# A top-4 router with tokens on partitions throughout, and a first gather for one expert

**Profiler page.** The page is one execution under the profiler, slowest core; times in us unless marked ns, Lnnn a source line. Parts: engine busy times, 40 slices in busy tenths (PEclk is TensorE's granted clock), DMA queues, the critical chain, the costliest instruction groups (busy, mean ns, idle before and its releaser), DMA issues.

```text
span 1173.8 us, 12271 instructions
## 1 busy us (share of the span) xinstructions
PE 1111.9 (95%) x5262; PEld 546.1 (47%) x5263; DVE 304.1 (26%) x575; ACT 190.9 (16%) x346; POOL 20.6 (2%) x45
## 2 busy tenths in 40 slices
PE   9999999999999999999998899999989999989997
PEld 6777676444444443333333333444334343433356
DVE  3155742312221231112111221122112111212135
ACT  3152151111111111111111111111111111101133
POOL 3003000000000000000000000000000000000000
PEclk9999999999999999999999999999999999999999
DMA  9463799899999999999999999999999999999941
GB/s 240 126 167 86 230 313 391 314 422 411 425 412 429 427 428 428 428 428 427 427 427 435 428 428 430 428 428 430 428 430 429 430 432 430 429 430 422 427 198 42
DMA packets 77904, 437.90 MB, mean 373 GB/s; under 512 B 6220, under 2 KB 54616, under 8 KB 56856
## 3 DMA queue, kind: packets, MB, share of 16 engines
q1 hardware_dynamic: 74224, 434.01, 90.3%
q10 hardware_dynamic: 3304, 2.55, 0.8%
q0 software_dynamic: 320, 0.53, 0.2%
HBM read 432.35 MB, written 4.72 MB: 372 GB/s over the span
## 4 chain that ended last, share of the span: by engine, by line
PE 57%; DMA 42%; ACT 1%; issue 0%; DVE 0%; DVEq 0%
PE ps L1093 55%; DMA ring<-in_w_gu 29%; DMA ring<-in_w_dn 7%; DMA late_pair<-in_w_dn 2%; DMA ring<-in_w_ple_gate 2%; PE ps L1558 1%; DMA tok<-in_x_prompt 0%; PE ps L1114 0%; PE ps L1393 0%; PE ps L1720 0%; PE ps L1595 0%; PE ps L1207 0%; PE ps L1194 0%; ACT aT L956 0%; ACT tok L1074 0%
## 5 line engine op out<-in xcount | busy, mean ns | idle before, releaser
L1093 PE MATMUL ps<-ring,aT 128*64 128x512 f32 x976 | 218.8, 602 | 14.8 <-DMA ring<-in_w_gu 13.4
L1093 PE MATMUL ps<-ring,s 128*64 128x512 f32 x912 | 203.7, 599 | 15.5 <-DMA ring<-in_w_gu 15.5
L1093 PE MATMUL ps<-ring,wst 128*64 128x512 f32 x768 | 172.7, 595 | 15.5 <-DMA ring<-in_w_dn 15.5
L2093 DVE TENSOR_SCALAR wst<-ps 128x512 f32<-128x512 f32 x32 | 22.1, 692 | 459.4 <-PE ps L1093 459.4
L1093 PEld LDWEIGHTS ps<-ring,aT 128*64 128x64 f32 x976 | 69.6, 138 | 151.7 <-issue 130.0
L1093 PEld LDWEIGHTS ps<-ring,s 128*64 128x64 f32 x912 | 63.5, 138 | 144.1 <-issue 118.5
L1093 PEld LDWEIGHTS ps<-ring,wst 128*64 128x64 f32 x768 | 55.1, 137 | 125.2 <-issue 111.9
L1093 PE MATMUL ps<-aT,wst 128*128 128x288 f32 x384 | 97.6, 410 | 0.0
L989 ACT ACTIVATE wst<-wst 128x512 f32<-128x512 f32 x32 | 20.2, 630 | 472.5 <-DVE wst L2093 472.5
L1093 PE MATMUL ps<-sel,tok 128*128 128x256 f32 (+1 forms) x432 | 93.4, 358 | 0.0
L1093 PEld LDWEIGHTS ps<-aT,wst 128*128 128x128 f32 x384 | 71.6, 190 | 21.6 <-issue 1.2
(11 more groups left out here) (271 smaller groups left out, 696.9 us busy)
## 6 DMA issues: line engine op xcount, KB each, us to landing
ring<-in_w_gu SPq DMA_DIRECT2D x30, 4096.0 KB, 22.0
ring<-in_w_gu SPq DMA_DIRECT2D x58, 2048.0 KB, 22.1
ring<-in_w_dn SPq DMA_DIRECT2D x47, 2048.0 KB, 26.6
late_pair<-in_w_dn SPq DMA_DIRECT2D x15, 2048.0 KB, 26.7
late_pair<-in_w_gu SPq DMA_DIRECT2D x9, 2048.0 KB, 18.1
wst<-in_w_in SPq DMA_DIRECT2D x28, 512.0 KB, 4.0
ring<-in_w_ple_gate SPq DMA_DIRECT2D x4, 1024.0 KB, 26.5
ring<-in_state_hgrn SPq DMA_DIRECT2D x4, 512.0 KB, 6.1
```

The lines of the kernel that those rows point to most:

```text
L1093: return pe.matmul(o, lhsT, rhs, start=start, stop=stop, skip_group_check=True)
L2093: dve.tensor_scalar(gbuf, ps[:, gu_bank(e, 0), :], SWIGLU_LIMIT, None, ALU.min).then_inc(gate_ready, 1)
```

**Timings so far.**

| What | Value |
|---|---|
| Median of three runs | 1174.98 us |
| Profiled execution, its own time | 1175.96 us |
| Its span, granted TensorE clock | 1173.8 us, 0.992 of full speed |
| TensorE busy | 1111.9 us (95%) |
| VectorE busy, ScalarE busy | 304.1 us (26%), 190.9 us (16%) |
| Read from HBM | 432.35 MB, 372 GB/s over the span |
| Chain that ended last | TensorE 57%, DMA 42% |

**Computes.**

```python
h = h + o                                   # after the mixers
xt = rms_norm(h, g_ffn)                     # T = 288 tokens, D = 1024
logits = xt @ w_router + b_router           # 32 experts
top_v, top_i = lax.top_k(logits, 4)
gates = jax.nn.softmax(top_v, axis=-1)
...
gu = xblk @ w_gu[e] + b_gu[e]               # per expert, rows of its own tokens
gate, up = jnp.split(gu, 2, axis=-1)
gate = jnp.minimum(gate, 7.0)
up = jnp.clip(up, -7.0, 7.0)
hid = (up + 1.0) * (gate * jax.nn.sigmoid(gate * 1.702))
y = hid @ w_dn[e] + b_dn[e]
out = sum over a token's four experts of gate_e * y
```

**Modification.** The router logits are formed with tokens on partitions (the chunk of aT is the stationary operand), three matmuls a chunk; the sums of squares are added up on VectorE for chunks 0 to 6 and reduced by matmuls with one output column per token tile, so that the reciprocal norm comes out as a column. The fixed turns of logits and norms are gone. The top four are struck out of the logits by match-and-replace, membership is where that changed something, and the gates are exponentials of all logits masked by membership. The first gather is for expert 0 alone (64 columns a matmul instead of 128); three more gathers (expert 0's second half, expert 1's halves) follow chunks 1, 2 and 4 of expert 0. Expert 0's gate/up product lies in banks 4 and 5, so its bias products wait for less; expert 2's bias is put in by TensorE (eight instructions) instead of VectorE.

```diff
-        SUM_BANK = (7, 0, 7)
+        SUM_BANK = (7, 4, 7)
...
-        XN_BANK = (2, 6, 4)
+        XN_BANK = (2, 6, 0)
...
         def gu_bank(e, b):
-            return (XG_BANK if e == 1 else 0) + b
+            return (4, XG_BANK)[e] + b if e < 2 else b
...
-            inv_rms(1)
-            act.wait_ge(rc_done, 1)
-            act.copy(rcol[:, 0:TT], ps[:, 0, 0:TT * P:P]).then_inc(rc_copied, 1)
-            act.copy(rcol[0:S, TT:NT], ps[0:S, 0, TT * P:TT * P + 1]).then_inc(rc_copied, 1)
-            act.wait_ge(rc_copied, 2)
-            for t, (t0, n) in enumerate(tiles):
+            act.wait_ge(ss_ready, 2)
+            for t, n in ((slice(0, TT), P), (slice(TT, NT), 2 * S)):
+                lk.add(act.activation(rcol[0:n, t], ps[0:n, SUM_BANK[1], t], ACT.Ln,
+                                      bias=eps[0:n, 0:1], scale=1.0 / D))
+            lk.wait()
+            act.activation(rcol[:], rcol[:], ACT.Exp, scale=-0.5).then_inc(rinv_ready, 1)
+            act.wait_ge(rinv_ready, 2)
...
+            act.activation(odds[:, :, 0:E], odds[:, :, 0:E], ACT.Exp).then_inc(pk_exp, 1)
...
+            def token_sums(c, first):
+                for p0, (t0, n), t in [(0, tiles[t], t) for t in range(NT)] + [(S, tiles[TT], TT)]:
+                    ins = mm(ps[p0:p0 + n, SUM_BANK[1], t:t + 1], squares[:, c, t0:t0 + n], ones[:, 0:1],
+                             first and t == 0, not first)
+                return ins
             def stream_chunk(c):
-                pe.wait_ge(sq_ready, SQ0 + c + 1)
                 pe.wait_ge(xg_ready, c + 1)
-                ins = mm(ps[E:2 * E, SUM_BANK[1], 0:T], ones[:, 0:E], squares[:, c, :], c == 0, c == KD - 1)
                 if c == KD - 1:
-                    ins.then_inc(ss_ready, 1)
-                ins = mm(ps[0:E, 1, 0:T], w_rt[:, c, :], aT[:, c, :], c == 0, c == KD - 1)
+                    pe.wait_ge(row_summed, 1)
+                    token_sums(0, True)
+                    pe.wait_ge(sq_ready, SQ0 + KD)
+                    token_sums(KD - 1, False).then_inc(ss_ready, 1)
+                for t, (t0, n) in enumerate(tiles):
+                    ins = mm(ps[0:n, 1, t * E:(t + 1) * E], aT[:, c, t0:t0 + n], w_rt[:, c, :], c == 0 and t == 0, c == KD - 1)
                 if c == KD - 1:
                     ins.then_inc(lg_done, 1)
...
-                    for t in range(TT):
+                    for t in range(NT):
...
-            pe.wait_ge(h_ready, KD)
-            for c in range(KD // 2):
-                rows_chunk(c, TT)
-            pe.wait_ge(lgs_ready, 1)
-            for t, (t0, n) in enumerate(tiles):
-                ins = pe.transpose(ps[0:n, 1, t * E:(t + 1) * E], lgs[:, t0:t0 + n], ident[0:E, 0:E])
-            ins.then_inc(lg_done, 1)
-            pe.wait_ge(rinv_ready, 2)
-            for t, (t0, n) in enumerate(tiles):
-                ins = pe.transpose(ps[0:n, 0, t * P:t * P + E], rinv[0:E, t0:t0 + n], ident[0:E, 0:E])
-            ins.then_inc(rc_done, 1)
-            for c in range(KD // 2, KD):
-                ins = rows_chunk(c, TT)
-            ins.then_inc(xn_done, 1)
-            def add_bias():
+            def add_bias(base):
                 for b, half in ((0, 0), (1, 1), (0, 1), (1, 0)):
                     r = slice(half * SLOTS, (half + 1) * SLOTS)
-                    mm(ps[r, b, :], ehot[r], bgu[r, b * BANK:(b + 1) * BANK], True, False)
+                    mm(ps[r, base + b, :], ehot[r], bgu[r, b * BANK:(b + 1) * BANK], True, False)
             pe.wait_ge(bgu_loaded, 16 * 4)
-            pe.wait_ge(lgs_ready, 2)
-            pe.wait_ge(rc_copied, 2)
+            pe.wait_ge(h_ready, KD)
+            pe.wait_ge(rinv_ready, 2)
             pe.wait_ge(bias_ready, 1)
-            add_bias()
+            add_bias(gu_bank(0, 0))
             pe.wait_ge(xn_copied, 1)
-            keep_busy(XN_BANK[0], 3)
...
-            def gather_first(i):
-                if i == 1:
+            def count_tokens():
+                for s, (_, m) in enumerate(tiles):
+                    ins = mm(ps[0:1, COUNT_BANK, 0:E], ones[0:m, 0:1], memb[0:m, s, :], s == 0, s == NT - 1)
+                ins.then_inc(rank_done, 1)
+            def gather_first(e, i):
+                if e == 0 and i == 1:
                     pe.wait_ge(cnt_ready, 1)
-                w = HALF_Q * SLOTS
+                if e:
+                    pe.wait_ge(xs_copied, i + 1)
                 for t in range(NT):
-                    pe.wait_ge(sel_ready, t + 1)
+                    pe.wait_ge(sel_ready, NT + 1 if e else t + 1)
+                    if e == 0 and i == 0 and t == TT:
+                        count_tokens()
+                        pe.wait_ge(xn_copied, NT)
+                        pe.wait_ge(tok_zeroed, 2)
+                        pe.wait_ge(rows_zeroed, 1)
                     for c in range(4):
-                        ins = mm(ps[:, XG_BANK + i, c * w:(c + 1) * w], tok[:, t, (4 * i + c) * P:(4 * i + c + 1) * P],
-                                 sel[:, t, 0:HALF_Q].rearrange("p x s -> p (x s)"), t == 0 and c == 0, t == NT - 1)
+                        x0 = (4 * e + c) * SLOTS
+                        ins = mm(ps[:, XG_BANK + i, x0:x0 + SLOTS], tok[:, t, (4 * i + c) * P:(4 * i + c + 1) * P],
+                                 sel[:, t, e, :], e == 0 and t == 0 and c == 0, t == NT - 1)
                 ins.then_inc(xg_done, 1)
...
                 if e and c == 0:
                     pe.wait_ge(bias_ready, 1 + 2 * e)
+                    if e == HALF_Q:
+                        add_bias(gu_bank(e, 0))
...
-            gather_first(0)
+            gather_first(0, 0)
             for e in range(E):
                 g, j = e // QUAD, e % QUAD
                 for c in range(KD):
                     gate_up(e, c)
                     if e == QUAD and c in (1, 3):
                         gather_chunk(1, 6 + c // 2)
-                    if e == 0 and c == 1:
-                        gather_first(1)
+                    if e == 0 and c in (1, 2, 4):
+                        gather_first(*{1: (0, 1), 2: (1, 0), 4: (1, 1)}[c])
...
+                if e == HALF_Q:
+                    dve.tensor_copy(ehot[:], pick[:, e:e + 1].to_broadcast([P, SLOTS])).then_inc(bias_ready, 2)
+                    return
...
+                if 1 <= c < KD - 1:
+                    dve.wait_ge(sq_ready, SQ0 + c + 1)
+                    ins = dve.tensor_tensor(squares[:, 0, :], squares[:, 0, :], squares[:, c, :], ALU.add)
+                    if c < KD - 2:
+                        lk.add(ins)
+                        lk.wait()
+                    else:
+                        ins.then_inc(row_summed, 1)
...
+            dve.wait_ge(rinv_ready, 2)
...
             lk.wait()
-            dve.nop().then_inc(lgs_ready, 1)
-            for t, (t0, n) in enumerate(tiles):
-                lk.add(dve.max(top8[0:n, t, :], logit[0:n, t, :]))
-            lk.wait()
-            for t, (t0, n) in enumerate(tiles):
-                lk.add(dve.max_index(idx8[0:n, t, :], top8[0:n, t, :], logit[0:n, t, :]))
-            dve.tensor_tensor(pk[:], top8[:, :, 0:TOPK], top8[:, :, 0:1].to_broadcast([P, NT, TOPK]), ALU.subtract) \
+            for t in range(NT):
+                lk.add(dve.max(top8[:, t, 0:8], logit[:, t, 0:E]))
+            lk.wait()
+            for t in range(NT):
+                first = top8[:, t, :].rearrange("p (a b) -> p a b", a=2)[:, :, 0:TOPK]
+                lk.add(dve.match_replace(taken[:, t, :], first, logit[:, t, :], -NEVER))
+            lk.wait()
+            dve.tensor_tensor(memb[:], taken[:, :, 0:E], logit[:, :, 0:E], ALU.not_equal).then_inc(memb_ready, 1)
+            dve.tensor_tensor(odds[:, :, 0:E], logit[:, :, 0:E], top8[:, :, 0:1].to_broadcast([P, NT, E]), ALU.subtract) \
                 .then_inc(pk_ready, 1)
...
-            lk.add(dve.tensor_scalar(idxf[:], idx8[:, :, 0:TOPK], 1.0, None, ALU.add))
-            lk.wait()
-            lk.add(dve.tensor_tensor(onehot.rearrange("p t k e -> p (t k) e"),
-                                     iota1[:, 0:E].unsqueeze(1).to_broadcast([P, NT * TOPK, E]),
-                                     idxf[:].rearrange("p t k -> p (t k)").unsqueeze(2).to_broadcast([P, NT * TOPK, E]), ALU.is_equal))
-            lk.wait()
-            lk.add(dve.tensor_tensor(gated[:, :, 0:2, :], onehot[:, :, 0:2, :], onehot[:, :, 2:4, :], ALU.add))
-            lk.wait()
...
-                dve.tensor_tensor(sel[:, t, 0:HALF_Q], iota1[:, 0:SLOTS].unsqueeze(1).to_broadcast([P, HALF_Q, SLOTS]),
-                                  rankp[:, t, 0:HALF_Q].unsqueeze(2).to_broadcast([P, HALF_Q, SLOTS]),
+                dve.tensor_tensor(sel[:, t, 0, :], iota1[:, 0:SLOTS], rankp[:, t, 0:1].to_broadcast([P, SLOTS]),
                                   ALU.is_equal).then_inc(sel_ready, 1)
...
+            dve.tensor_tensor(sel[:, :, 1, :], iota1[:, 0:SLOTS].unsqueeze(1).to_broadcast([P, NT, SLOTS]),
```

(136 more changed lines are left out.)

9 lines of the change are left out of this document (removed).

**Forecast.** The prediction took the weight stream, started by TensorE's slot releases up to about 288 us, as the bound. Costs of 6.4 us less 2.3 gave +4.1, about one perhaps swallowed: 1178.2 us, range 1175.0 to 1180.2.

**Effect.** Slower: a run takes 0.8% more time than it did.

The change makes the kernel slower: 1184.9 us median (1183.16 to 1186.11) against 1174.71 us before (1174.2 to 1176.13), a ratio of 1.008 (95% interval 1.007 to 1.0091), so about 10 us. The profiled execution took 1185.19 us, its span is 1183.1 us (before: 1175.96 and 1173.8 us).

The account below looks back on a forecast made before the run.

Parts of the forecast that it names:

- expert 2's bias: Behind the start of expert 0's product: expert 2's bias products on TensorE were to cost +1.9 us.
- the last point at which the stream runs short: At 286 to 288 us (share 0.92): TensorE's slot releases up to there count, and the shift is carried to the end.
- the router was to bring expert 0's product forward by 2.3 us: Ahead of expert 0's product, which started at 211.64 us: it was to start some 2.3 us earlier.
- The products of the chunks ahead: Ahead of the router's end: rows and logits of three token tiles were to make these chunks about 0.9 us slower.
- The membership: Ready at 206.28 us before: a replacing pass and one comparison were to bring it about 1.1 us earlier.
- The bias products were to move: Ahead of expert 0's product: 1.93 us of bias products were to go before the membership, into TensorE's waiting time.
- The first gather was to shrink: Ahead of expert 0's product: with 64 columns it was to go from 2.94 us to an estimated 2.5 us.
- Wrong by size: the gathers: Behind expert 0's start: three gathers of 2.5 us instead of one of 2.94 us were to cost +4.5 us.
- the load queue was to swallow about a microsecond: Between TensorE's delay and the kernel's end: the queue's spare depth might take about one of the +4.1 us.
- A rival that fell: At expert 0's first chunks: gathers hold back slots and restart the stream late; moving them was to save 3 to 6 us.

**Why the prediction had the direction right and the size wrong.**

**The main cause.** The change makes the kernel about 10 us slower because it gives TensorE more work in the stretch in which the stream of weights waits for the slots that TensorE gives back. From 200 to 300 us that stream moved 343 GB/s in the changed kernel and 383 before, 4.0 MB less. From 300 us on it ran at full share in both (1.00 to 1.01 up to 1100 us, 428 GB/s on average), and at that rate 4.0 MB are 9.3 us, an estimate that meets what the span is longer. By stages the change adds 7.4 us between expert 0's and expert 3's products (72.48 to 79.87 us) and 2.7 us from the late output projections to expert 0's product (32.70 to 35.39 us); the front, which the change hardly touches, happened to be 0.9 us shorter in that execution. The largest part is the gathers, the matmuls that pick out an expert's token rows: with nothing changed but four gathers of 64 columns in place of two of 128, the old kernel took 1180.58 us beside 1174.87, and 5.89 us more from expert 0 to expert 3.

**Right: the direction, and which engine counts.** The prediction argued that the time follows TensorE's work ahead of the last point at which the stream runs short, about 288 us. It read that point from one stretch of 2 us with a share of 0.92; over 280 to 300 us the share was 1.00. That the stream runs full from about there on is right all the same. With the pair gathered together again in the changed kernel, the stage shrank by 5.89 us; with expert 2's bias put back on VectorE as well it was back at 72.48 us, exactly that of before, 1.5 us less again (the prediction had 1.9 us; the eight instructions took 1.93 us, but the kernel before idled some 0.3 us in that place).

**Wrong, the step that failed: the router was to bring expert 0's product forward by 2.3 us; it delayed it.** In the changed kernel that product started 1.8 us later. With the router and the new banks alone, all gathers and expert 2's bias as before, the kernel took 1179.09 us beside 1175.65, and the way from the late projections to expert 0's product 3.1 us more than before. That step had four terms, which as written add up to 2.6 us and not 2.3:

- The products of the chunks ahead were given +0.9 us; they took 2.2 us more (21.78 to 23.97 us). Each chunk is now stationary three times for the logits and three times for the rows: four chunks' logits took 2.93 us in 24 instructions, where the logits and sums of four chunks had run side by side in 2.1 us, and the rows of the third token tile, which had stood behind the last chunk, came on top.
- The membership was given 1.1 us and came about 1.4 us earlier, counted from the last chunk's sums (5.56 us before, 4.18 after). But the ranks began 2.1 us behind it (206.20 to 208.30 us), because TensorE was still at expert 0's bias products. A shorter chain on VectorE gives nothing when the engine that it serves is not waiting.
- The bias products were to move into time in which TensorE waits. There was too little: before, TensorE had idled 0.54 us ahead of them and spent 0.77 us behind them on fill-in products (205.71 to 206.48 us), which the change drops. In the changed kernel it did not idle at all between the last chunk and the first gather's copy. The bias products grew from 1.93 to 3.04 us, since the granted clock fell to 0.5 behind the sums of squares, which now have one output column. With 128-column sums in the router part the clock stayed at 1.00, and the way to expert 0 was 1.1 us shorter, still 2.0 us longer than before.
- The first gather was to shrink to 2.5 us; with 24 instructions of 64 columns it takes 2.89 us on the old router.

**Wrong by size: the gathers.** The prediction had +4.5 us, from 2.5 us for a gather of 64 columns, a spacing of 0.103 us read off six other instructions. Six were too few to read it from: the twenty around them, of 64 and of 128 columns in turn, were spaced by 0.114 us (151.63 to 153.91 us). A gather of 64 columns takes as long as one of 128: 24 weight loads of 128 columns, spaced by 2.82 us / 24 = 0.118 us. The Trainium skill, page "TensorE: Matmul & The Clock Gate", section "LDWEIGHTS (loading the stationary operand)", says that a weight load's time goes with the columns of the stationary operand; by its formula 128 columns are 107 ns, an estimate from that page. The trace agrees in that, with a figure 7% higher: the 24 loads of a gather take 2.75 us, 0.115 us each, with 64 moving columns and with 128. Splitting a gather along the moving side therefore doubles its cost: two gathers more at 2.82 us are 5.6 us, and 5.9 us were measured.

**Wrong: the load queue was to swallow about a microsecond.** It swallowed nothing that shows. Expert 3's product started 9.19 us later, TensorE's first wait for weights came 9.19 us later, and the span was 9.3 us longer.

**A rival that fell.** The stream of weights is visibly thinner in the changed kernel (DMA share 0.74 in 220 to 240 us against 0.95), and one could blame the place of the gathers, between the chunks that free its first slots. With expert 1's two gathers moved behind chunk 5, the second slot was free 3 us earlier, and the kernel took 1183.86 us, one to two microseconds less than the changed kernel: the pause of the stream only moved. The thin stream is the way by which TensorE's work reaches the end of the kernel; where among these chunks the work stands counts for little.

Put together, the terms are +5.9 for the gathers, +1.5 for the bias and +2.7 for the router, 10.1 us, where the prediction had +4.5, +1.9 and -2.3, less a microsecond of slack. The measured medians differ by 10.2 us. That the two agree to a tenth is luck: the terms come from single executions, whose fronts differ by a microsecond.

What stays open: whether work added to TensorE between 300 us, where the stream runs full, and TensorE's first wait for weights (438.4 us before, 447.6 us after) would cost time; no run adds any there. Open is also how the clock's lows are spread over executions. The kernel with wide sums and narrow gathers held the clock behind its sums and lost it in other places (189 and 216 us), and took 1184.7 to 1192.3 us, so what the lows cost on average isn't measured.

**What to carry to other kernels.**

Where a stream of loads waits for slots that one engine gives back, add up that engine's instructions up to the point from which the stream runs full, and check the sum against the bytes that the stream moved up to there; shortening another engine's chain gives nothing unless the first is seen waiting for it, and work moved "into its waits" needs waits in the rows. Cost a matmul with few moving columns by its weight loads (here 0.118 us each for 128 stationary columns, with 64 columns moving or 128), so a gather that is split along the moving side pays its loads twice, while its two halves of four chunks each, split along the stationary side, share them out. Sums with one output column are not free either: look at the granted clock behind them.

**What the runs showed of the hardware that was not expected.**

Behind 16 sums with one output column and six logit products with 32, the granted clock fell from 1.00 to 0.50 for about 3.5 us, and eight 512-column products took 2.94 to 3.58 us instead of 1.93, in the profiled executions of all four kernels with such sums. The same sums with 128 output columns took 2.04 us instead of 1.46, and the clock held at 1.00 there in the two kernels that had them. A fall came without such sums, too: 24 logit products with 32 columns held 1.00 in five kernels, and in the sixth the clock fell to 0.50 right behind them. The first 20 us of the program, the same work in all kernels here but for memsets, put the late projections anywhere from 178.05 to 181.42 us, with the clock of 10 to 20 us between 1.00 and 0.66 (in the execution with 0.66 the clock also fell in other places behind it).
